# A mixture-of-experts trunk: rows gathered in three bf16 parts, results scattered in two fp32r parts

### What is the reference?

```python
def hier_moe(h, w_group, b_group, w_router, b_router, w_gate, w_up, w_down):
    ...
    expert = g_idx[:, None] * EXPERTS_PER_GROUP + top_i.astype(jnp.int32)   # 2 of 16 for each token
    ...
    def expert_block(args):
        xb, e = args
        return (jax.nn.silu(xb @ w_gate[e]) * (xb @ w_up[e])) @ w_down[e]
    y_buf = lax.map(expert_block, (x_buf, blk_e)).reshape(p, d)
    y_buf = y_buf * w_buf[:, None].astype(y_buf.dtype)
    out = jax.ops.segment_sum(y_buf, tok_buf, num_segments=n)
```

### What does the change do?

The rows `fn` are kept in three bf16 parts: high and middle are made by ScalarE, the remainders by VectorE. The table `take` has 64 columns, and each gather is twelve bf16 matmuls, each writing one half of a bank through one half of the array's columns. The scatter's table `giveT` becomes a table of zeros and ones; the weight of each slot goes to `w_slot`, and y is multiplied by it as it leaves its bank, into a high fp32r part by ScalarE and a low one by VectorE. The scatter runs over both parts.

```diff
         cum_neg = sb("cum_neg", [96, SW], BF16)
 
-        fn_high = rounded("fn_high", [P, NT, D], v_at)
-        fn_low = rounded("fn_low", [P, NT, D], attention_at)
+        def part(name, at):
+
+            return nc.alloc_sbuf_tensor_at(name, [P, NT, D], BF16, offset=at)
+
+        fn_parts = [part("fn_high", v_at), part("fn_mid", v_at + 2 * NT * D),
+                    part("fn_low", attention_at)]
         v_flat = attention[:, :, :].rearrange("p a b -> p (a b)")[:, NT * D:]
...
         qk_flat = qkT[:, :, :].rearrange("p a b -> p (a b)")
         xT = qk_flat[:, 0:512].rearrange("p (s h t) -> p s h t", s=SUB, h=2)
-        take = rounded("take", [P, NT, 3 * SLOTS], attention_at + 4 * (NT * D + 512))
-        giveT = [qk_flat[:, 1024 + T * i:1024 + T * (i + 1)] for i in range(2)]
+        take = nc.alloc_sbuf_tensor_at("take", [P, NT, SLOTS], BF16,
+                                       offset=attention_at + 4 * (NT * D + 512))
+        giveT = [rounded(f"giveT{i}", [P, T], qkT_at + 4 * (1024 + T * i)) for i in range(2)]
         give = qk_flat[:, 768:1024].rearrange("p (t s) -> p t s", t=NT)
         gathered_sb = qk_flat[:, 1536:2048]
         sig = qk_flat[:, 2048:2560]
         hid = qk_flat[:, 2560:3072]
         hidT = qk_flat[:, 3072:3584].rearrange("p (s t) -> p s t", s=SUB)
-        y_sb = qk_flat[:, 3584:4096]
+        y_high = rounded("y_high", [P, HALF], qkT_at + 4 * 3584)
+        y_low = rounded("y_low", [P, HALF], attention_at + 2 * NT * D)
+        w_slot = attention[:, :, :].rearrange("p a b -> p (a b)")[:, D + HALF:D + HALF + 2]
+        rest = qk_flat[:, 2048:2048 + D]
 
...
                     root_guess(s, roots_before(layer, f"ffn{t}"), P, t, t + 1, 1.0 / D)
                     act.wait_ge(s.hn_ready, 4 * layer + NT + t + 1)
-                    act.activation(fn_high[:, t, :], x_sb[:, t, :], ACT.Copy,
+                    act.activation(fn_parts[0][:, t, :], x_sb[:, t, :], ACT.Copy,
                                    scale=root_y[:, t:t + 1]).then_inc(rows_high, 1)
-                act.wait_ge(rt_shift, layer + 1)
-                act.activation(rt[:, 2], rt[:, 1], ACT.Exp).then_inc(rt_exp, 1)
+                    if t == 1:
+                        act.wait_ge(rt_shift, layer + 1)
+                        act.activation(rt[:, 2], rt[:, 1], ACT.Exp).then_inc(rt_exp, 1)
+                    act.wait_ge(rest_ready, NT * layer + t + 1)
+                    act.activation(fn_parts[1][:, t, :], rest, ACT.Copy).then_inc(rows_mid, 1)
                 def leave_gathered(n):
...
                         act.activation(sig, GATE[:, :], ACT.Exp, scale=-1.0).then_inc(s.gate_exp, 1)
                         leave_gathered(after)
-                        act.wait_ge(s.giveT_psum, now)
-                        act.activation(giveT[k % 2], GATE[:, 0:T], ACT.Copy).then_inc(s.giveT_ready, 1)
+                        act.wait_ge(s.giveT_ready, now)
                         act.wait_ge(*used(s, quad, k, 5))
-                        act.activation(y_sb, Y[:, :], ACT.Copy).then_inc(s.y_ready, 1)
+                        act.activation(y_high[:, :], Y[:, :], ACT.Copy,
+                                       scale=w_slot[:, k % 2:k % 2 + 1]).then_inc(s.y_high, 1)
...
                     dve.wait_ge(s.hn_ready, 4 * layer + NT + t + 1)
                     dve.wait_ge(rows_high, NT * layer + t + 1)
-                    stt(fn_low[:, t, :], x_sb[:, t, :], root_y[:, t:t + 1],
-                        fn_high[:, t, :].bitcast(F32), ALU.mult, ALU.subtract).then_inc(rows_low, 1)
+                    stt(rest, x_sb[:, t, :], root_y[:, t:t + 1], fn_parts[0][:, t, :], ALU.mult,
+                        ALU.subtract).then_inc(rest_ready, 1)
+
+                def lowest(t):
+                    dve.wait_ge(rest_ready, NT * layer + t + 1)
+                    dve.wait_ge(rows_mid, NT * layer + t + 1)
+                    tt(fn_parts[2][:, t, :], rest, fn_parts[1][:, t, :], ALU.subtract
+                       ).then_inc(rows_low, 1)
 
                 add(0)
                 add(1)
                 norm(0)
                 low(0)
-                for t in range(NT):
-                    for side in (0, 2):
-                        ts(take[:, t, SLOTS * side:SLOTS * (side + 1)], slot_id[:, 0, :], -1.0, None,
-                           ALU.is_equal)
                 add(2)
                 leave_transposed(layer, 1, gain_ffn, (0, 1), 0)
+                lowest(0)
                 add(3)
                 leave_transposed(layer, 1, gain_ffn, (2, 3), 0)
                 norm(1)
-                return low
+                return low, lowest
 
...
                 own(tt(out_ap, d, spread(rt[:, 5, :, 0:1], [P, NT, 4]), ALU.is_equal))
 
-            def route(layer, low):
+            def route(layer, low, lowest):
                 s = layers[layer]
...
                         own(last)
                         make_take(layer, 0)
+                        lowest(1)
                 own(reduce(most[:, 0:1], Y[:, NT * N_EXPERTS:(NT + 1) * N_EXPERTS], AX_X, ALU.max))
...
             def make_take(layer, n):
                 for t in range(NT):
-                    last = ts(take[:, t, SLOTS:2 * SLOTS], slot_id[:, 0, :],
+                    last = ts(take[:, t, :], slot_id[:, 0, :],
                               slot_of[:, t, bass.ds(n, 1)], None, ALU.is_equal)
...
                             stt(o2, o2, g_sub[:, :], SUB_BANKS[g][:, :], ALU.mult, ALU.mult
                                 ).then_inc(s.sub_applied, 1)
-                low = mixed_and_normed(layer)
+                low, lowest = mixed_and_normed(layer)
                 if layer == 0:
                     dve.wait_ge(router_loaded, ROUTER)
-                route(layer, low)
+                route(layer, low, lowest)
                 make_give(layer, 0)
...
                                               ).then_inc(s.hidT_ready, 1)
                         dve.wait_ge(s.giveT_psum, turns(quad, k + 1))
+                        nc.vector.tensor_reduce(w_slot[:, k % 2:k % 2 + 1], GATE[:, 0:T], AX_X, ALU.max)
+                        ts(giveT[k % 2][:, :], GATE[:, 0:T], 0.0, None, ALU.is_gt
+                           ).then_inc(s.giveT_ready, 1)
                         make_give(layer, turns(quad, k + 1))
+                        dve.wait_ge(s.y_high, turns(quad, k + 1))
+                        stt(y_low[:, :], Y[:, :], w_slot[:, k % 2:k % 2 + 1],
+                            y_high[:, :].bitcast(F32), ALU.mult, ALU.subtract).then_inc(s.y_low, 1)
                 for q in range(4):
...
                 def gather(n):
                     pe.wait_ge(s.take_ready, n)
-                    for t in range(NT):
-                        for i, part in enumerate((fn_high, fn_low)):
+                    for i, (rows_made, part) in enumerate(zip((rows_high, rows_mid, rows_low), fn_parts)):
+                        pe.wait_ge(rows_made, NT * (layer + 1))
+                        for t in range(NT):
                             for h in range(2):
-                                side = SLOTS * (1 - h)
-                                last = mm(MISC[:, :], take[:, t, side:side + P],
+                                last = mm(MISC[SLOTS * h:SLOTS * (h + 1), :], take[:, t, :],
                                           part[:, t, HALF * h:HALF * (h + 1)],
-                                          start=(t == 0 and i == 0 and h == 0),
-                                          stop=(t == NT - 1 and i == 1 and h == 1))
+                                          start=(i == 0 and t == 0), stop=(i == 2 and t == NT - 1))
                     last.then_inc(s.gathered, 1)
...
                 def scatter(count, k):
 
-                    pe.wait_ge(s.y_ready, count)
                     pe.wait_ge(s.giveT_ready, count)
-                    for t in range(NT):
-                        for half in range(2):
-                            r = slice(SLOTS * half, SLOTS * (half + 1))
-                            last = mm(ACC[2 * t + half][:, :], giveT[k % 2][r, P * t:P * (t + 1)],
-                                      y_sb[r, :], start=False, stop=False, skip_group_check=True)
-                            last.then_inc(s.scattered, 1)
-
-                pe.wait_ge(rows_low, NT * (layer + 1))
+                    pe.wait_ge(s.y_high, count)
+                    pe.wait_ge(s.y_low, count)
+                    for y in (y_high, y_low):
+                        for t in range(NT):
+                            for half in range(2):
+                                r = slice(SLOTS * half, SLOTS * (half + 1))
+                                last = mm(ACC[2 * t + half][:, :], giveT[k % 2][r, P * t:P * (t + 1)],
+                                          y[r, :], start=False, stop=False, skip_group_check=True)
+                                if y is y_low:
+                                    last.then_inc(s.scattered, 1)
+
                 gather(1)
...
                         if k >= 1:
```

(7 more changed lines are left out.)

### Where does the old version spend its time?

The page is one execution under the profiler, slowest core; times in us unless marked ns, Lnnn a source line. Parts: engine busy times, 40 slices in busy tenths (PEclk is TensorE's granted clock), DMA queues, the critical chain, the costliest instruction groups (busy, mean ns, idle before and its releaser), DMA issues.

```text
span 1235.4 us, 13941 instructions
## 1 busy us (share of the span) xinstructions
PE 1156.8 (94%) x5646; PEld 550.5 (45%) x5646; DVE 422.8 (34%) x748; ACT 189.8 (15%) x374; POOL 7.2 (1%) x36
## 2 busy tenths in 40 slices
PE   5997999999999999989979989899999999999897
PEld 4895453333333333333369854433333333333332
DVE  2655253232222322222265672532223222222223
ACT  3326311000000100000044161100000000000000
POOL 2000000000000000000000000000000000000000
PEclk9999999999999999999999999999999999999999
DMA  9665059999999999999995450899999999999995
GB/s 328 196 276 205 1 205 412 418 419 431 427 430 428 430 427 430 427 430 428 421 365 187 152 205 1 358 429 416 421 428 429 428 428 430 428 429 428 429 428 240
DMA packets 53904, 439.30 MB, mean 356 GB/s; under 512 B 14192, under 2 KB 14192, under 8 KB 29296
## 3 DMA queue, kind: packets, MB, share of 16 engines
q1 hardware_dynamic: 53872, 438.85, 85.8%
HBM read 437.79 MB, written 1.05 MB: 355 GB/s over the span
## 4 chain that ended last, share of the span: by engine, by line
PE 75%; DMA 18%; DVE 4%; ACT 2%; issue 1%; POOL 1%; DVEq 0%; POOLq 0%; SPq 0%; ACTq 0%
PE bank L1475 42%; DMA ring<-in_moe_w_up 11%; PE bank L1373 8%; DMA ring<-in_moe_w_gate 6%; PE bank L1413 4%; PE bank L1453 4%; PE bank L1487 4%; PE bank L1368 3%; PE bank L1463 1%; PE bank L1519 1%; PE bank L1292 1%; PE bank L1203 1%; PE bank L1512 1%; PE bank L1383 1%; PE bank L1243 1%
## 5 line engine op out<-in xcount | busy, mean ns | idle before, releaser
L1475 PE MATMUL bank<-ring,qkT 128*64 128x512 f32 x2944 | 653.1, 595 | 27.9 <-DMA ring<-in_moe_w_gate 15.4
L1475 PEld LDWEIGHTS bank<-ring,qkT 128*64 128x64 f32 x2944 | 204.4, 137 | 452.4 <-issue 406.3
L1167 DVE TENSOR_SCALAR qkT<-qkT 128x512 f32<-128x512 f32 x32 | 13.7, 428 | 484.6 <-ACT qkT L742 484.6
L1169 DVE RECIPROCAL qkT<-qkT 128x512 f32<-128x512 f32 x32 | 107.3, 3353 | 1.1
L1487 PE MATMUL bank<-qkT 64*128 64x512 f32 x256 | 63.6, 615 | 5.6 <-ACT qkT L747 5.6
L1174 DVE TENSOR_TENSOR qkT<-bank,qkT 128x512 f32<-128x512 f32 x32 | 22.1, 692 | 131.5 <-PE bank L1475 131.5
L747 ACT ACTIVATE qkT<-bank 128x512 f32<-128x512 f32 x32 | 19.1, 597 | 304.4 <-PE bank L1475 304.4
L1413 PE MATMUL bank<-ring,hn 128*128 128x512 f32 x128 | 55.7, 593 | 1.2 <-ACT hn L657 0.7
L742 ACT ACTIVATE qkT<-bank 128x512 f32<-128x512 f32 x32 | 19.1, 598 | 241.4 <-PE bank L1475 241.4
L932 DVE TENSOR_TENSOR w_low<-ring,w_high 128x2048 fp32r<-128x2048 f32 x22 | 49.4, 2286 | 11.6 <-ACT w_high L590 11.6
L1453 PE MATMUL bank<-fn_high,take 128*128 128x512 f32 x136 | 45.9, 419 | 2.8 <-DVE take L1057 2.8
(11 more groups left out here) (214 smaller groups left out, 867.4 us busy)
## 6 DMA issues: line engine op xcount, KB each, us to landing
ring<-in_moe_w_gate SPq DMA_DIRECT2D x64, 2048.0 KB, 22.0
ring<-in_moe_w_down SPq DMA_DIRECT2D x64, 2048.0 KB, 24.8
ring<-in_moe_w_up SPq DMA_DIRECT2D x56, 2048.0 KB, 24.3
ring_spare<-in_moe_w_up SPq DMA_DIRECT2D x8, 2048.0 KB, 26.3
ring<-in_ab_w_in SPq DMA_DIRECT2D x12, 1024.0 KB, 14.2
ring<-in_c_w_in SPq DMA_DIRECT2D x12, 1024.0 KB, 14.4
ring<-in_ab_w_out SPq DMA_DIRECT2D x2, 2048.0 KB, 15.2
ring<-in_c_w_out SPq DMA_DIRECT2D x2, 2048.0 KB, 15.4
```

The source lines that it names most:

```text
L1169: nc.vector.reciprocal(sig, sig).then_inc(s.gate_step, 1)
L1475: last = mm(b[SLOTS * half:SLOTS * (half + 1), :], left(h, k), expert_rhs(slot, k, half), start=(h == 0 and k == 0), stop=(h == 1 and k == ...
```

### How long did it take before?

| | |
|---|---|
| median of 3 runs | 1237.94 us (1233.87 to 1238.1) |
| the profiled execution | 1237.52 us, span 1235.4 us |
| TensorE (PE) busy | 1156.8 us, 94% of the span |
| VectorE (DVE) busy | 422.8 us, 34% |
| ScalarE (ACT) busy | 189.8 us, 15% |
| queue of the weights | 438.85 MB, 85.8% of 16 engines' span |
| mean granted clock of TensorE | 0.994 of full speed |

### What did the forecast say?

The stream of weights was taken to bound each layer's loop; no change at its start and -0.85 + 0.75 - 0.3 = -0.4 us per layer at its end gave about -1 us: 1236.9 us, between 1232 and 1241.

### Did it help?

Run time stayed within half a per cent, down by 0.3%.

| | before | after |
|---|---|---|
| median of 14 runs | 1236.49 us (1233.87 to 1240.83) | 1232.97 us (1230.02 to 1236.7) |
| ratio to before, 95% interval | | 0.997 (0.9957 to 0.9983) |
| span of the profiled execution | 1235.4 us | 1229.6 us |
| TensorE busy | 1156.8 us | 1107.0 us |

The account below looks back on a forecast made before the run.

Parts of the forecast that it names:

- the two ends of a loop: Around the weight stream, once per layer: start unchanged within 0.3 us, end -0.4 us; about -1 us for both layers.
- strongest way to slower: Added row work and low part of y lengthen both serial stretches in full: 6.4 us, 1244 us; chance of slower 0.04.
- That the stream of weights sets the end of each loop, and most of TensorE's saving becomes waiting: Expert loop: weights arrive at 429 GB/s however busy TensorE is; it catches up earlier, then waits longer.
- That the saving is worth nothing in the loop but at its two ends: Middle of the expert loop: shorter gather and scatter gain nothing; only what surrounds the stream counts.
- That the first gather starts the loop no later, within 0.3 us: Loop start: middle copy, lowest part and last third of a gather, 3.1 us, fit in 3.67 us; no change.
- The room of 3.67 us: Loop start: time from the end of the second token half's remainder, 174.44, to the taking of the gather's result, 178.11.
- That the loop's end gains 0.4 us in each layer: Loop end: down matmuls 0.85 us earlier, low part and hand-off 0.75 us later, copies out 0.3 us sooner; -0.4 us.

Follow-up runs that it names:

- the scatter half alone: Kernel before with only the scatter changed: unweighted fp32r table, y in a weighted high and a low part; 1233.89 us, ratio 0.9979.
- the gather half alone: Kernel before with only the gather changed: rows in three bf16 parts, 64-column table, scatter of before; 1233.61 us, ratio 0.9973.

### Why the prediction held in its range, and which of its steps failed

**The main cause.** The change made the kernel 3.5 us faster (ratio 0.997, 0.9957 to 0.9983). The main cause that the runs show is that less work on TensorE closed holes in the stream of weights, short stretches below its usual 428 GB/s, in the first 90 us of a loop. Before, the stream fell in the second layer's loop to 394 and 407 GB/s in two windows of 14 us; with the change it holds 428 to 430 there, and that loop fell from 442.37 to 440.31 us (442.46 in a second trace of the kernel before). The first layer's loop took 441.95 and 441.13 us in the two traces of before and 440.71 with the change. The loops account for 2.5 to 3.3 us; why they are not the whole account of the 3.5 stands at the end of this part. That TensorE's work does it was shown by giving work back: with each gather in the loop done twice the rates fell to 405 and 421 GB/s again, and the kernel took 1237.45 us, a ratio of 1.000 (0.9983 to 1.0016) to before. It was shown from the other side too: with the middle and low parts left out of the loop's gathers and scatters, TensorE's busy time fell another 23.5 us and the time stayed, 1232.9 us.

**The number held in part by luck.** About 1 us of gain was forecast (1236.9 us) and 3.5 us came; 1232.97 us is within 1 us of the lower end of the range, 1232. The forecast gain was to come from the two ends of a loop, which gave none, and the gain that the runs show came from the loop's own early stretch, which the prediction had set at nothing. Its strongest way to slower, 6.4 us for row work and the low part of y in full, did not come: the start of the second layer's loop came 0.1 us later, and the ends grew by 0.1 and 0.2 us.

**That the stream of weights sets the end of each loop, and most of TensorE's saving becomes waiting: right.** TensorE's busy time fell by 49.8 us, and the idle time before the expert matmuls rose from 27.9 to 61.3 us.

**That the saving is worth nothing in the loop but at its two ends: this step failed.** The prediction took the rate of 429 GB/s from stretches that began 115 and 274 us behind a loop's first gate matmul, and let it stand for all of the loop. The beginning is another regime. The ring is full when the loop starts, so the stream can only run as TensorE hands buffers back, and few requests are outstanding: in the first 60 us of the first layer's loop before the change a gate unit landed 10.4 us after its issue (median), and 2 MB at 428 GB/s are 4.9 us, so about two units were under way; over the whole kernel it was 22.0 us. With so thin a stock a pause in TensorE's releases shows in the stream. In the second layer's loop before the change, the first request for an expert's two down units and the next request for a gate unit lay 16.21 us apart, and within the 3.3 us behind the later one the stream carried 254 GB/s for 2 us; with the change they lay 14.52 us apart. In all eight traces and both layers, the window from 42 to 56 us behind the first gate matmul, which holds this request, carried 391 to 417 GB/s where they lay 15.41 us or more apart, and 424 to 430 where they lay 15.32 us or less apart. What the transfers themselves do then is open: before the change the busy share of the DMA engines fell to 0.71 in those 2 us, as of a queue run nearly dry, but with each gather done twice the rate fell at the same place (311 GB/s in one microsecond) at a share of 1.00. The page already had a sign: the GB/s row of before shows 412, 418 and 419 in the first slices of the first loop, against 427 to 431 in the ten behind them.

Which half did it: alone, the shorter gather (about 0.75 us less for an expert) brought the second layer's loop to 440.34 us, and the shorter scatter (0.8 us less) to 441.35. The gather's twelve bf16 matmuls of 512 columns took 1.29 us. On the full array 24 bf16 matmuls of 384 columns took 4.08 us in the run that filled TensorE's idle time between the layers; by that, twelve of 512 columns one after another would take about 2.7 us (an estimate), so by this they ran two at a time. The Trainium skill's page "TensorEngine Tiling (Array Packing)", section "Key Properties", says that tiles of the array work independently and can multiply in parallel; the trace agrees.

**That the first gather starts the loop no later, within 0.3 us: right.** From the output projection to the first gate matmul the second layer took 43.32 us before and 43.42 after. The middle copy (1.06 us), the lowest part (1.23 us) and the last third of the gather took 3.14 and 3.13 us in the two layers, from the end of the remainder to the taking of the result; the prediction's sum was 3.1. The room of 3.67 us that it read in the first layer was 3.03 us in the second: in the first, the eight matmuls that transpose x_sb ahead of the first gather took 5.38 us instead of 3.68, and the granted clock was 0.69 there.

**That the loop's end gains 0.4 us in each layer: wrong by half a microsecond.** From the last wait for a unit to the first copy out it became 0.1 to 0.2 us longer (15.99 to 16.11 and 16.20 us). In the second layer, the shorter scatter ahead of the down matmuls gave 0.66 us by the start of the copy of y behind them, not 0.85. From there to the last scatter the high part (0.69 us, before 0.60), the low part (0.75 us) and their hand-offs added 0.97 us, not 0.75. The copies began only 0.19 us sooner behind the scatter's start, not 0.3.

**What the prediction did not have: the clock at the layers' switch.** From the first layer's first copy out to the second layer's first projection matmul the two traces of before took 13.33 and 13.43 us, the change 16.04, the scatter half alone (rows and gather as before) 16.02, the gather half alone 13.33. All four traces with the scatter half and nothing put into TensorE's idle time took 15.7 to 16.0 us there, 2.2 to 2.7 more than without it; 24 matmuls put into that idle time undid it (12.44 us). Of the 2.7 us lost, 2.46 lie in the forget gate's 16 matmuls, 6.15 us instead of 3.69 at a lower granted clock.

**What stays open.** By the stretches, the change gains 1.2 and 2.1 us in the two loops against the first trace of before and loses 2.7 us at the switch, about 0.6 us in all; against the second trace it gains 0.4 and 2.2 us and loses 2.6, which leaves nothing. The trace of after and the second trace of before, alike in their first projection, differ by 0.9 us in span. Of the 5.8 us between the spans of the first trace of before and of after, 3.3 us lie ahead of the first output projection and 1.5 us behind the last layer's first copy out, which the change does not touch. The medians differ by 3.5 us (2.1 to 5.3 by the interval). Executions of the kernel before spread over 10 us (1232.39 to 1242.77), and the traces show stretches that vary by themselves, 2.5 us in the first projection alone. The scatter half alone has the same gap: by its trace it gained 1.0 us in the second layer's loop, at most 0.5 in the first, and lost 2.6 to 2.7 us at the switch, and still its median lay 3.5 us below that of before. So the medians hold about 3 us or more that these stretches do not explain. Which of them came out better in the timed runs with the change is not known.

### What carries over to other kernels?

A stream of weights that is saturated on average need not be so from its first byte: read its rate in short windows from the start of the loop, where the ring is full and few requests are outstanding, and beside it the intervals between the requests, before writing off work on the engine that hands the buffers back. Test such a bound from both sides, by giving work back and by taking more away. And shortening work next to a wait, or lengthening the wait, can cost clock in what follows, so price the stretch behind the change too.

### What did the runs show of the hardware that was not expected?

TensorE's granted clock fell between the layers in the change as in before, but longer. These are windows around the transposes and the forget gate, two of before and two of after; the third number from the end is the granted clock:

```profile
628.00:632.31 4.31, 3.33 (x17) 3.15 (x17) 3.43 (x7) 2.27 (x2) 0.00 (x0) 0.67 1.05 387
632.31:636.00 3.69, 3.69 (x18) 2.87 (x19) 3.69 (x2) 3.65 (x3) 0.00 (x0) 1.00 1.05 387
...
623.07:626.80 3.73, 3.69 (x16) 3.28 (x16) 2.68 (x5) 2.17 (x2) 0.00 (x0) 0.50 1.07 390
626.80:633.70 6.90, 6.16 (x18) 4.31 (x19) 5.08 (x3) 5.60 (x4) 0.00 (x0) 0.58 1.04 381
```

In before it was 0.67 during the transposes and back at 1.00 for the forget gate's matmuls. 0.50 is the lower of the two levels, 1.2 of 2.4 GHz. What TensorE did ahead of it: in before it waited 0.70 us for y, worked 1.99 us on the scatter and waited 4.94 us for the normalized rows; in after it waited 1.73 us, worked about 1.2 us and waited 5.55 us. With a mean of 0.58 over them, the 16 forget-gate matmuls took 6.15 us instead of 3.69. The Trainium skill's page "TensorE: Matmul & The Clock Gate", section "Part 1: The HAM clock gate (the "warmup" mystery)", says that a clock gate halves TensorE's clock by how busy the engine is; the trace agrees, 0.50 behind the longer wait and 3.69 us again where the wait was filled.
